# Reordering the RWKV scan: the mask, the substitution, the decay products and the store of the inverted blocks

### Which function is being tuned?

```python
def rwkv7_scan(r, decay, k, v, kk, b, reverse):
    def step(S, inp):
        r_t, w_t, k_t, v_t, kk_t, b_t = inp
        sa = jnp.einsum('bhij,bhj->bhi', S, -kk_t)
        S = (S * w_t[:, :, None, :] + sa[..., None] * b_t[:, :, None, :]
             + v_t[..., None] * k_t[:, :, None, :])
        return S, jnp.einsum('bhij,bhj->bhi', S, r_t)
    S0 = jnp.zeros((B, H, N, N), r.dtype)
    _, y = lax.scan(step, S0, xs, reverse=reverse)
    return jnp.moveaxis(y, 0, 1)

y = (rwkv7_scan(r_h, heads(decay[:, :, 0]), k_h, v_h, kk, b_h, False)
     + rwkv7_scan(r_h, heads(decay[:, :, 1]), k_h, v_h, kk, b_h, True))
```

### What was edited?

Five things are done. The first mask (`nm`) of sub-step n + 1 is made at the end of pass u, before the last substitution steps of n, and no longer at the start of the next pass. Substitution steps 0 to 8 of n move ahead of the levels of m, and steps 9 to 14 stay at the end (before: 0 to 3 between `t5` and `xt`, the rest at the end). The six instructions of the decay products are split into three parts, between `t4` and `zz` and between `t5` and `xt`. The store of the inverted blocks and the copy of the identity into Z16 go from SyncE's queue and GpSimd to ScalarE's queue and ScalarE; the decay exponentials on ScalarE move into the next pass. N16 has two buffers, and SyncE and GpSimd issue the loads of blocks ahead of the loads of the inverse.

```diff
-        self.eye16, self.N16 = sb("eye16", ...), sb("s_N16", [32, 2, 16, 16])
+        self.eye16, self.N16 = sb("eye16", ...), [sb("s_N16", [32, 2, 16, 16]) for k in range(2)]
...
 rwkv_scan_sp
+        def back(n):
+            sp.wait_ge(self.t_zo["out", n], self.pool["zero"])
+            self.inverse_back(sp, self.t_z, n, range(0, 8, 2))
         for n in range(NSUB):
             sp.wait_ge(dve["nm", n, 1])
-            sp.e.dma_start(nd[n % 2]..., self.NM[n % 3][:, :, 0, :]).then_inc(*self.t_n.one("out", n))
+            sp.e.dma_start(nd[n % 2]..., self.NM[n % 3][:, :, 0, :]).then_inc(*self.t_no.one("out", n))
+            sp.wait_ge(self.t_no["out", n])
+            self.blocks_there(sp, self.t_n, n, range(0, 5))
             if n:
-                sp.wait_ge(self.t_z["out", n - 1], self.pool["zero"])
-                self.inverse_back(sp, self.t_z, n - 1, range(0, 8, 2))
-            sp.wait_ge(self.t_n["out", n])
-            self.blocks_there(sp, self.t_n, n, range(0, 5))
+                back(n - 1)
...
-            sp.wait_ge(dve["x16", n])
-            sp.e.dma_start(zd[n % 2]..., self.Z16[:]...).then_inc(*self.t_z.one("out", n))
...
 rwkv_scan_act
+            if u % 2 and (u + 3) // 2 < NBLK:
+                self.exps_act((u + 3) // 2)
+            if u >= 0:
                 for d in range(2):
                     ... U ...
+            if 0 <= u + 1 < NSUB:
+                act.wait_ge(dve["x16", u + 1])
+                act.e.dma_start(self.dram["zd"][(u + 1) % 2]..., self.Z16[:]...).then_inc(*self.t_zo.one("out", u + 1))
             ... y ...
             if u + 2 < NSUB:
+                act.wait_ge(self.t_zo["out", u + 1] if u + 1 >= 0 else self.t_misc["r_const"])
+                act.e.activation(self.Z16[:, :, 1], self.eye16[:], ACTF.Copy).then_inc(*act.one("one", u + 2))
                 ... BKT ...
-            if u % 2 == 0 and (u + 4) // 2 < NBLK:
-                self.exps_act((u + 4) // 2)
...
 rwkv_scan_pool
         for n in range(NSUB + 1):
+            if n < NSUB:
+                pool.wait_ge(self.t_no["out", n])
+                self.blocks_there(pool, self.t_nb, n, range(5, 8))
             if n:
-                pool.wait_ge(self.t_z["out", n - 1], pool["zero"])
+                pool.wait_ge(self.t_zo["out", n - 1], pool["zero"])
                 self.inverse_back(pool, self.t_zb, n - 1, range(1, 8, 2))
-            if n < NSUB:
-                pool.e.tensor_copy(self.Z16[:, :, 1], self.eye16[:]).then_inc(*pool.one("one", n))
-                pool.wait_ge(self.t_n["out", n])
-                self.blocks_there(pool, self.t_nb, n, range(5, 8))
...
 rwkv_scan_dve
-        products(0)
+        for part in range(3):
+            products(0, part)
+        masked(0, 0)
         for u in range(-2, NSUB):
             ... S ...
-                (masks nm of n and mm of n)
+                masked(1, n)
             ... scaled, y ...
-            if u + 3 < NSUB:
-                products(u + 3)
+            if n < NSUB:
+                self.substitute_dve(n, 0, 9)
             ... t4 ...
+            if u + 3 < NSUB:
+                products(u + 3, 0)
             ... zz, t5 ...
-            if n < NSUB:
-                self.substitute_dve(n, 0, 4)
+            if u + 3 < NSUB:
+                products(u + 3, 1)
+            if u + 3 < NSUB:
+                products(u + 3, 2)
             ... xt ...
+            if n + 1 < NSUB:
+                masked(0, n + 1)
             if n < NSUB:
-                self.substitute_dve(n, 4, 15)
+                self.substitute_dve(n, 9, 15)
```

More of the change, by code:

```diff
@@ L223, in __init__ @@
         self.t_zb, self.t_nb = self.transfer("t_zb"), self.transfer("t_nb")
+        self.t_no, self.t_zo = self.transfer("t_no"), self.transfer("t_zo")
         self.t_x = [self.transfer(f"t_x{k}") for k in range(3)]
@@ L402, in plan_block1 @@
         self.En, self.Eb = sb("s_En", [PART, LANES, 2, CH]), sb("s_Eb", [PART, LANES, 2, CH + 1])
-        self.eye16, self.N16 = sb("eye16", [32, 2, 16, 16]), sb("s_N16", [32, 2, 16, 16])
+        self.eye16, self.N16 = sb("eye16", [32, 2, 16, 16]), [sb("s_N16", [32, 2, 16, 16]) for k in range(2)]
         self.XT, self.S = ([sb(n, [PART, LANES, CH]) for k in range(2)] for n in ("s_XT", "s_S"))
@@ L1422, in blocks_there @@
             for d in range(2):
-                eng.e.dma_start(self.N16[4 * k:4 * k + 4, d], nd[n % 2, 4 * d:4 * d + 4, 16 * k:16 * k + 16, 16 * (k % 4):16 * (k % 4) + 16]) \
+                eng.e.dma_start(self.N16[n % 2][4 * k:4 * k + 4, d], nd[n % 2, 4 * d:4 * d + 4, 16 * k:16 * k + 16, 16 * (k % 4):16 * (k % 4) + 16]) \
                     .then_inc(*counter.one("in", n))
@@ L1445, in rwkv_scan_sp @@
             sp.wait_ge(dve["nm", n, 1])
-            sp.e.dma_start(nd[n % 2].rearrange("l p c -> p l c"), self.NM[n % 3][:, :, 0, :]).then_inc(*self.t_n.one("out", n))
+            sp.e.dma_start(nd[n % 2].rearrange("l p c -> p l c"), self.NM[n % 3][:, :, 0, :]).then_inc(*self.t_no.one("out", n))
+            sp.wait_ge(self.t_no["out", n])
+            self.blocks_there(sp, self.t_n, n, range(0, 5))
             if n:
-                sp.wait_ge(self.t_z["out", n - 1], self.pool["zero"])
-                self.inverse_back(sp, self.t_z, n - 1, range(0, 8, 2))
-            sp.wait_ge(self.t_n["out", n])
-            self.blocks_there(sp, self.t_n, n, range(0, 5))
+                back(n - 1)
             if n % 2 and (n + 3) // 2 < NBLK:
                 sig((n + 3) // 2)
-            sp.wait_ge(dve["x16", n])
[L1455 to L1458, removed]
+        back(NSUB - 1)
         i = self.i
@@ L1614, in rwkv_scan_act @@
                     act.e.activation(self.U[:, L[d]], self.hb(d, 2, 256), ACTF.Copy).then_inc(*act.one("U", u, d))
+            if 0 <= u + 1 < NSUB:
+                act.wait_ge(dve["x16", u + 1])
+                act.e.dma_start(self.dram["zd"][(u + 1) % 2].rearrange("k x d w i c -> (k x) (d w i c)"), self.Z16[:].rearrange("p d w i c -> p (d w i c)")) \
+                    .then_inc(*self.t_zo.one("out", u + 1))
             if 0 <= u < NSUB // 2:
@@ L1632, in rwkv_scan_pool @@
         for n in range(NSUB + 1):
+            if n < NSUB:
+                pool.wait_ge(self.t_no["out", n])
+                self.blocks_there(pool, self.t_nb, n, range(5, 8))
             if n:
-                pool.wait_ge(self.t_z["out", n - 1], pool["zero"])
+                pool.wait_ge(self.t_zo["out", n - 1], pool["zero"])
                 self.inverse_back(pool, self.t_zb, n - 1, range(1, 8, 2))
-            if n < NSUB:
-                pool.wait_ge(self.t_misc["r_const"])
-                pool.e.tensor_copy(self.Z16[:, :, 1], self.eye16[:]).then_inc(*pool.one("one", n))
-                pool.wait_ge(self.t_n["out", n])
-                self.blocks_there(pool, self.t_nb, n, range(5, 8))
         self.meet(self.pool, "rwkv_scan")
@@ L1647, in substitute_dve @@
         if first == 0:
-            dve.wait_ge(self.pool["one", n])
+            dve.wait_ge(self.act["one", n])
             dve.wait_ge(self.t_n["in", n], self.t_nb["in", n])
-        N, Z = self.N16[:, 0], self.Z16[:, 0, 1]
+        N, Z = self.N16[n % 2][:, 0], self.Z16[:, 0, 1]
         def both(x, second, first, rest):
@@ L1677, in both, with products @@
             return bass.AP(tensor=x.tensor, offset=x.offset, ap=[x.ap[0], [y.offset - x.offset, 2]] + list(x.ap[1:]))
-        def products(n):
+        def products(n, part):
             t, AR, BK, F = n // 2, self.AR[n % 3], self.BK, self.F[n % 3]
@@ L1691, in products @@
             end = both(self.Eb[:, L[0], s, CH:CH + 1], self.Eb[:, L[1], s_b, 0:1])
[L1692 to L1702, removed]
-        products(0)
+            if part == 0:
+                dve.wait_ge(act["Ei", t, 0], act["Ei", t, 1])
+                if n >= 3:
+                    dve.wait_ge(pe["yy", n - 3, 1])
+                if n:
+                    dve.wait_ge(pe["tr", n - 1, 1])
+                dve.c.tensor_tensor(lanes(F[:]), lanes(self.last[:]), end, ALU.mult).then_inc(*dve.one())
+                dve.e.tensor_tensor(lanes(AR[:, :, 0]), both(self.kk[:, :, W], self.kk[:, :, W_b]), Ex, ALU.mult).then_inc(*dve.one())
+            elif part == 1:
+                dve.e.tensor_tensor(lanes(BK[:, :, 0]), both(self.bb[:, :, W], self.bb[:, :, W_b]), En, ALU.mult).then_inc(*dve.one())
+                dve.e.tensor_tensor(lanes(AR[:, :, 1]), both(rkv[:, 0:4, W], rkv[:, 0:4, W_b]), Ei, ALU.mult).then_inc(*dve.one())
+            else:
+                dve.e.tensor_tensor(lanes(BK[:, :, 1]), both(rkv[:, 4:8, W], rkv[:, 4:8, W_b]), En, ALU.mult).then_inc(*dve.one())
+                dve.c.tensor_copy(lanes(self.last[:]), end).then_inc(*dve.one("pr", n))
@@ new lines, in masked @@
+        def masked(w, n):
+            to, name = ((self.NM[n % 3], "nm"), (self.MM[n % 3], "mm"))[w]
+            for d in range(2):
+                dve.wait_ge(pe[("gb", "gk")[w], n, d])
```

(5 more changed lines are left out.)

### Where does the old version spend its time?

One profiled execution on the slowest core, in us unless ns is written; L12 is line 12 of the kernel. 1 busy time (PEld: TensorE's weight loads), 2 busy tenths in 40 slices (PEclk: granted clock), 3 DMA queues, 4 the chain that ended last, 5 costly groups with the idle time before them and its releaser, 6 DMA issues.

```text
span 3486.2 us, 58522 instructions
## 1 busy us (share of the span) xinstructions
PE 3188.2 (91%) x25755; PEld 2622.4 (75%) x25755; DVE 2211.3 (63%) x2948; ACT 971.9 (28%) x1514; POOL 469.5 (13%) x373
## 2 busy tenths in 40 slices
PE   6988788979987999999999897998998799999996
PEld 4777767778885878888888676875667688888885
DVE  5758655778887444444444575997556566666666
ACT  4544233312113221111111444112663111111112
POOL 2530023423224000000000121000001011111110
PEclk9979788989998999999999998999999899999999
DMA  4410044322224011111111202114001111111111
GB/s 131 122 66 14 16 142 138 111 45 42 37 36 166 19 55 51 40 55 53 38 55 43 91 31 74 49 43 99 2 2 61 43 49 49 49 49 49 49 49 67
DMA packets 242726, 207.27 MB, mean 59 GB/s; under 512 B 66744, under 2 KB 205255, under 8 KB 241959
## 3 DMA queue, kind: packets, MB, share of 16 engines
q1 hardware_dynamic: 223527, 176.82, 17.1%
q10 hardware_dynamic: 13824, 25.17, 2.2%
q0 software_dynamic: 5120, 1.53, 0.5%
HBM read 171.93 MB, written 29.64 MB: 58 GB/s over the span
## 4 chain that ended last, share of the span: by engine, by line
PE 70%; DVE 17%; ACT 5%; POOL 2%; issue 2%; DMA 2%; SPq 1%; ACTq 0%; DVEq 0%; POOLq 0%
PE ps L2169 23%; PE ps L2184 17%; PE ps L2031 5%; PE ps L636 3%; PE ps L637 3%; PE ps L638 3%; DVE Yc L2794 2%; DVE s_tmp L1662 2%; DVE s_Z L1663 2%; PE ps L2893 2%; PE ps L2921 1%; PE ps L2911 1%; PE ps L1480 1%; POOL a_x L2544 1%; PE ps L1008 1%
## 5 line engine op out<-in xcount | busy, mean ns | idle before, releaser
L3198 DVE TENSOR_TENSOR H<-H,ps 128x1024 f32<-128x1024 f32 x256 | 312.7, 1221 | 181.6 <-PE ps L2184 174.8
L2334 DVE TENSOR_TENSOR fsum<-fsum,ps 128x1024 f32<-128x1024 f32 x168 | 205.2, 1221 | 312.4 <-PE ps L2184 310.3
L2184 PE MATMUL ps<-dh,hh 128*128 128x512 f32 x864 | 340.0, 393 | 19.9 <-DVE hl L2149 13.9
L2184 PE MATMUL ps<-dl,hh 128*128 128x512 f32 x864 | 338.7, 392 | 0.0
L2184 PE MATMUL ps<-dh,hl 128*128 128x512 f32 x864 | 338.6, 392 | 0.0
L2169 PE MATMUL ps<-hn_h,uh 128*128 128x512 f32 x704 | 275.8, 392 | 7.2 <-DVE ul L1779 4.7
L2169 PE MATMUL ps<-hn_l,uh 128*128 128x512 f32 x704 | 275.4, 391 | 0.0
L2169 PE MATMUL ps<-hn_h,ul 128*128 128x512 f32 x704 | 275.3, 391 | 0.0
L2169 PE MATMUL ps<-hx_h,uh 128*128 128x512 f32 x512 | 200.9, 392 | 8.4 <-DVE hx_l L2149 5.3
L2184 PEld LDWEIGHTS ps<-dh,hh 128*128 128x128 f32 x864 | 163.8, 190 | 58.0 <-DVE hl L2149 15.6
L2169 PE MATMUL ps<-hx_l,uh 128*128 128x512 f32 x512 | 200.4, 391 | 0.0
(11 more groups left out here) (473 smaller groups left out, 7345.8 us busy)
## 6 DMA issues: line engine op xcount, KB each, us to landing
aw<-in_w_ada_dram ACTq DMA_DIRECT2D x96, 256.0 KB, 2.9
uw<-in_w_mlp_dram SPq DMA_DIRECT2D x32, 512.0 KB, 4.3
dw<-in_w_mlp_dram SPq DMA_DIRECT2D x32, 512.0 KB, 5.2
uw<-in_ffn_gate_dram SPq DMA_DIRECT2D x22, 512.0 KB, 4.0
uw<-in_ffn_up_dram SPq DMA_DIRECT2D x22, 512.0 KB, 5.3
dw<-in_ffn_down_dram SPq DMA_DIRECT2D x22, 512.0 KB, 5.9
cw<-in_w_in_dram SPq DMA_DIRECT2D x20, 512.0 KB, 3.8
o_w<-in_w_out_dram SPq DMA_DIRECT2D x16, 512.0 KB, 9.9
```

The lines of the kernel that those rows point to most:

```text
L2184: mm = pe.e.matmul(ps[:, 2 * pair + hf, :], v[s][:, blk(t)], w[:, half(hf)], start=(m == 0), stop=(m == 2))
L2334: return dve.c.tensor_tensor(f, f, new, ALU.add) if g else dve.c.tensor_copy(f, new)
L3198: return dve.c.tensor_tensor(h, h, self.ps[:, 4 + 2 * (t % 2):6 + 2 * (t % 2), :], ALU.add)
```

### How fast was the old version?

| what | value |
|---|---|
| median of the runs | 3489.02 us |
| the profiled execution's own time | 3487.46 us |
| span of its profile | 3486.2 us |
| VectorE busy over the span | 2211.3 us (63%) |
| TensorE busy over the span | 3188.2 us (91%) |
| scan: starts of the first and the last of the 16 transposing copies (L1665) | 725.55 and 1061.85 us, 22.4 us a sub-step |

### What happened to the run time?

Run time went up by 0.95%.

| what | before | changed |
|---|---|---|
| median of the runs of this comparison | 3492.19 us (4 runs) | 3524.48 us (4 runs) |
| ratio, changed to before | | 1.0095, 95% interval 1.0077 to 1.0113 |
| profiled execution's own time | 3487.46 us | 3520.24 us |
| span of its profile | 3486.2 us | 3518.9 us |
| start of the transposing copy of sub-step 0 | 725.55 us | 731.97 us |

The change made the kernel slower by about 33 us. The copies place the loss: 6.4 us are lost before the first one, 26.1 us (15 x 1.74) between the first and the last, and nothing behind (2424.4 us before and 2424.6 us changed from the last copy's start to the end of the span). The mean of 1.74 us hides one sub-step: up to the start of the 15th copy (1039.27 us before, 1075.45 us changed) 14 sub-steps are 2.13 us longer each, and the last one is 3.70 us shorter, 18.88 us against 22.58.

The account below looks back on a forecast made before the run. VectorE was taken to set the scan's pace at 22.4 us a sub-step. A loss of 15 x 1.6 = 24 us plus some 5 us at the head gave +29, taken as 26: 3515 us, range 3490 to 3537.

Parts of the forecast that it names:

- The stall: Before substitution step 0: blocks' DRAM trip 9.4 us against 6.3 us of cover, so 3.1 us stall, 2.4 in second half.
- The early masks behind the products: Early mask waits for its Gram matmuls, half of a 3.9 us run plus last mask, against 1.9 us work: 0.7 us idle.
- The waits that would be filled: VectorE's waits before `t4` and `zz`, 2.1 us a sub-step: about 1.9 us regained by substitution and products; 0.2 us stays.
- The sum: Net loss 1.9 us a sub-step in first half, 1.2 in second: 15 x 1.6 = 24 us, plus head: +29, taken as 26.
- at the head: Products of sub-step 1 no longer run in the wait for blocks and delay the chain by some 5 us.
- The strongest way to faster: Blocks' trip under 6.5 us, no stall, 15 sub-steps gain about 1.2 us each: 3471 us; faster by over 0.3%: 0.17.

### Why the prediction came out right, and where its steps missed

The main cause of the measured outcome, 3492.2 to 3524.5 us, ratio 1.0095 (1.0077 to 1.0113), is the stall of VectorE before the first substitution step, for diagonal blocks that go from the mask through DRAM. With blocks in their place that had landed long before (those of sub-step 0), and the identity copy made one sub-step ahead as well, the stall was gone and the kernel took 3498.0 us, ratio 1.0011 (0.9995 to 1.0027) to the kernel before. With nothing changed but two of the leading steps moved behind the levels it took 3504.2 us, ratio 1.0034 (1.0017 to 1.0050).

- **The stall.** The prediction took the trip from the one sub-step of before where nothing hid it, 9.4 us, set 6.3 us of cover against it and forecast 3.1 us of stall, 2.4 in the second half. The trace of the changed kernel has trips of 8.2 to 11.1 us and 33.7 us of waits before the first step in the 14 sub-steps from 740 us on (one of 3.8 us is put down to ScalarE), 2.9 us a sub-step in the first half and 1.8 in the second, where another 0.3 us lies before the output sum. This held. It had missed that a second gate stands close by: the identity copy waits for the store of the inverted blocks, and with the blocks' gate alone removed (blocks of the sub-step before used) some 23 of the 33 us came back, by the ratios, and not all (3503.3 us, ratio 1.0028).
- **The early masks behind the products.** Forecast 0.7 us idle a sub-step, measured 10.1 us in 14, 0.72.
- **The waits that would be filled.** Forecast 1.9 us a sub-step, half of it before `t4` and half before `zz`. The first half came: 14.8 us of waits before `t4` fell to 1.4, though 3.9 of the 14.8 had lain in the last sub-step alone. The second did not: 15.1 us before `zz` became 14.6 in the same 14 sub-steps. This is the step that missed. Both halves together gave 1.1 us a sub-step and not 1.9. Where TensorE kept its clock the products filled the gap before `zz` as forecast, down to 0.25 us.
- **The clock, which the prediction had no term for.** In 7 of 13 sub-steps the granted clock fell, to a mean of 0.86 to 0.94. Five of the seven have 2.2 to 3.1 us of TensorE idle between the first level's matmuls and the next, while VectorE did the substitution, and the other two 1.9 and 2.0 us just ahead of the first level's matmuls, which waited for the inverted blocks. After a gap of 2.2 us the next matmuls took 3.6 us in place of 2.1, and VectorE waited 1.9 us for them. The page "TensorE: Matmul & The Clock Gate" of the Trainium skill (section "What's actually happening") says that the clock is gated by how busy the array has been; by that, such a gap can cost more than itself, and the trace agrees that the slow matmuls stand behind the idle stretches. By the rows the slow clock put back some 11 us, an estimate: in the seven sub-steps VectorE waited 1.1 to 2.0 us before `zz` in place of 0.25, and 1.2 us more in sum before the second level's mask. With filler matmuls in the gap the clock was back in 11 of 13 sub-steps and the time was not (3525.6 us, ratio 1.0087, 1.0058 to 1.0116); as the filler took 2.3 us and in places delayed the matmuls behind it, this does not settle the term's size. In the kernel without the stall the clock was back in 11 of 13 sub-steps as well, with no filler, and 6.2 us of waits before `zz` were left of 15.7. So most of the slow clock came with the stall and is part of what the stall cost.
- **A gain that the prediction left out.** In the kernel before, one product instruction on VectorE took 1.1 us in place of 0.68 in 11 of 13 sub-steps, while GpSimd copied the identity. With the copy on ScalarE all take 0.68 us: 0.4 us a sub-step less work, about 6 us in all. In the sum of work and waits it made up for part of the missing fill; no run changed it alone.
- **The sum.** Forecast 1.6 us a sub-step and 5 us at the head; measured 1.74 and 6.4. The sum was near (3515 us forecast, range 3490 to 3537), and partly by luck: an unseen loss at `zz` and an unseen gain at the products stood against each other, and so did a larger loss in 14 sub-steps and a gain in the last. The 14 were 2.13 us longer each, in the second half (2.14 us, forecast 1.2) no less than in the first. The last, with no products and no further mask to make, was 3.70 us shorter: the leading substitution steps fill the 3.9 us that VectorE had waited there before `t4`. The prediction had no term for it.
- **The strongest way to faster** was a trip under 6.5 us with queues free of other loads. No trip in the trace was shorter than 8.2 us.

Two ideas of mine fell in the experiments. That the decay products, put back whole ahead of the substitution, would cover the trip: that kernel took 3540.4 us, ratio 1.0122 (1.0105 to 1.0139), since the products wait for TensorE to be done with their buffer. And that the early mask is nearly harmless: with substitution and products in their old places, and all else as changed, the kernel took 3518.9 us, ratio 1.0067 (1.0052 to 1.0082), as 1.2 us of masks lengthen the loop that set the pace before. How the trip would fare without the early mask in the changed order was not tried, and the moves of the store, of the identity copy and of the exponentials were not undone one by one.

### What carries over to other kernels?

In a software pipeline look for loops and not only for idle engines: list each chain that leads from an instruction to the same instruction one sub-step later, transfers included, and sum each before anything is reordered. Moving work into the gap of one loop takes it out of the cover of another; here the best split that was tried was where both loops were nearly equal (steps 0 to 6 ahead: 22.9 and 22.6 us by the sums, 23.1 us measured), not where one gap was full. And a trip through DRAM of small transfers is best measured where nothing hides it, in the pipeline's head.

### What did the runs show of the hardware?

A VectorE instruction with two operands in SBUF is held up by a GpSimd copy. Before, timelines of GpSimd and of VectorE in one sub-step:

```profile
887.14 0.62 POOL L1638 COPY s_Z<-eye 32x512 f32<-32x512 f32 x1
```

```profile
887.20 1.12 DVE L1699 TENSOR_TENSOR s_BK<-r_bb,s_En 128x512 f32<-128x512 f32 x1
888.24 0.68 DVE L1700 TENSOR_TENSOR s_AR<-r_rkv,s_Eb 128x512 f32<-128x512 f32 x1
```

The first of two equal instructions starts inside the copy and takes 0.44 us more. It is the copy and not the instruction that does it: where the copy began later, the slow one was the next product (the first product began at 798.00 us and took 0.69 us, the copy at 798.08, the second product at 798.60, and it took 1.10 us). After the copy had gone to ScalarE, the same form took 679 to 681 ns in all 14 cases:

```profile
L1706 DVE TENSOR_TENSOR s_BK<-r_bb,s_En x14: 679/680/681, 749.1 to 1067.4; 128x512 f32<-128x512 f32 x14
```

The page "SBUF — State Buffer" of the Trainium skill (section "Who interferes with whom") states that VectorE and GpSimd share a pair of ports, and that a VectorE instruction with two SBUF inputs contends there with a GpSimd instruction that reads SBUF. The trace agrees: the excess of 0.44 us lies within the 0.56 us that the copy had left.

The other surprise was that the granted clock can fall after short idle stretches, and need not. In the changed kernel 2.2 us between `p4` and `l4` were followed by 0.54, and gaps of 2.8 and 3.1 us by matmuls at the lower level too; one of 2.5 us (before 1038.0 us) was followed by 1.00, and so was an idle stretch of 1.96 us in the kernel before (865.7 to 867.7 us). Two of the seven falls came without such a gap between `p4` and `l4`, but behind 1.9 and 2.0 us of idle ahead of `p4`, one of them this:

```profile
985.26 1.81 PE L1480 MATMUL ps<-s_ZZ,s_NM 64*64 64x64 f32 x32 [1.87 <-DMA s_ZZ<-zd_dram]
```

So each of the seven had 1.9 to 3.1 us of idle just before it, and stretches of that length passed without a fall too. The runs do not settle what tells these apart.
